# The mixing stage of a fused layer: rings of four, an unrolled schedule, and normalisation on ScalarE

### What is the reference?

```python
mixed = g_a * u_a + g_b * u_b                        # 2048 x 1024, from the stage before
mix = mixed @ w_o                                    # w_o is 1024 x 1024
x = layer_norm(DN_ALPHA * x + g1 * mix, ln1_g, ln1_b)
h = layer_norm(x) * (1.0 + sc2) + sh2
logits = h @ w_router + b_router                     # 32 experts
```

### What was edited?

R = 4 buffers instead of two for the tiles `x`, `r`, `x1`, `xn` and the small statistics. The loops are written out by tile instead of in a rolled loop of two. SyncE loads the first token tile ahead of `w_o`, and the parameters behind it, and `x` has semaphores of its own. PE waits for `w_o` block by block in the first half of the first tile. Both normalisations move from one DVE operation each to an ACT operation with bias and scale, for which DVE computes a bias of one column. The order and the lags of the jobs on each engine are new. The semaphore names and GpSimd's `shift` and `store`, which change their indices alone, are cut.

```diff
@@ -1364,153 +1364,193 @@
         def pair(name, shape, dt=F32):
             return [sb(f"{name}{i}", shape, dt) for i in range(2)]
         mt, mt_hi, mt_lo = pair("m", [P, KD, P]), pair("m_hi", [P, KD, P], F32R), pair("m_lo", [P, KD, P], F32R)
-        xt, r, x1, xn = pair("x", [P, D]), pair("r", [P, D]), pair("x1", [P, D]), pair("xn", [P, D])
-        st, mv, sd, rs = pair("st", [P, 2, 6]), pair("mv", [P, 2]), pair("sd", [P, 1]), pair("rs", [P, 1])
-        st2, mv2, sd2, rs2 = pair("st2", [P, 2, 6]), pair("mv2", [P, 2]), pair("sd2", [P, 1]), pair("rs2", [P, 1])
+        R = 4
+
+        def ring(name, shape, dt=F32):
+            return [sb(f"{name}{i}", shape, dt) for i in range(R)]
+        xt, r, x1, xn = ring("x", [P, D]), ring("r", [P, D]), ring("x1", [P, D]), ring("xn", [P, D])
+        st, mv, sd, rs, nb = ring("st", [P, 2, 6]), ring("mv", [P, 2]), ring("sd", [P, 1]), ring("rs", [P, 1]), ring("nb", [P, 1])
+        st2, mv2, sd2, rs2, nb2 = ring("st2", [P, 2, 6]), ring("mv2", [P, 2]), ring("sd2", [P, 1]), ring("rs2", [P, 1]), ring("nb2", [P, 1])
...
             @block.sync
             def _(sp):
-                for k in range(KD):
+                def load_wo(k):
                     wait(sp, wo_split, k - NWO + 1)
                     apart(sp, S)
                     sp.dma_start(wo[k % NWO][:], A["w_o"][k * P:(k + 1) * P, :]).then_inc(wo_in[k % NWO], 16)
 
-                def params():
-                    sp.dma_start(wr[:], A["w_router_t"].rearrange("p (k n) -> p k n", k=KD)).then_inc(par_in, 16)
-                    for dst, name in ((br, "b_router"), (lg, "ln1_g"), (lb, "ln1_b")):
-                        sp.dma_start(dst[:], A[name][0].partition_broadcast(P)).then_inc(par_in, 16)
-                    for dst, i in ((g1, ADA_G1), (sh2, ADA_SH2), (sc2, ADA_SC2)):
-                        sp.dma_start(dst[:], S.ada_d[0, i * D:(i + 1) * D].partition_broadcast(P)).then_inc(par_in, 16)
-
-                def load(q, s):
-                    t = 2 * q + s
-                    wait(sp, summed, t - 1)
+                def load_m(t):
+                    wait(sp, m_split, t - 1)
                     apart(sp, S)
-                    sp.dma_start(mt[s][:], S.mixin_d[:, bass.ds(t * P, P)].rearrange("(k p) t -> p k t", p=P)).then_inc(t_in[s], 16)
-                    sp.dma_start(xt[s][:], A["x"][bass.ds(t * P, P), :]).then_inc(t_in[s], 16)
-                    if isinstance(q, int) and t == 0:
-                        params()
-                pipeline(sp, TT, 2, [(0, load)])
+                    sp.dma_start(mt[t % 2][:], S.mixin_d[:, t * P:(t + 1) * P].rearrange("(k p) t -> p k t", p=P)).then_inc(t_in[t % 2], 16)
+
+                def load_x(t):
+                    wait(sp, summed, t - R + 1)
+                    apart(sp, S)
+                    sp.dma_start(xt[t % R][:], A["x"][t * P:(t + 1) * P, :]).then_inc(x_in[t % R], 16)
+
+                load_m(0)
+                for k in range(NWO):
+                    load_wo(k)
+                sp.dma_start(g1[:], S.ada_d[0, ADA_G1 * D:(ADA_G1 + 1) * D].partition_broadcast(P)).then_inc(par_in, 16)
+                load_x(0)
+                for k in range(NWO, KD):
+                    load_wo(k)
+                load_m(1)
+                sp.dma_start(wr[:], A["w_router_t"].rearrange("p (k n) -> p k n", k=KD)).then_inc(par_in, 16)
+                for dst, name in ((lg, "ln1_g"), (lb, "ln1_b"), (br, "b_router")):
+                    sp.dma_start(dst[:], A[name][0].partition_broadcast(P)).then_inc(par_in, 16)
+                for dst, i in ((sc2, ADA_SC2), (sh2, ADA_SH2)):
+                    sp.dma_start(dst[:], S.ada_d[0, i * D:(i + 1) * D].partition_broadcast(P)).then_inc(par_in, 16)
+                load_x(1)
+                for t in range(2, TT):
+                    load_m(t)
+                    load_x(t)
 
...
-                def affine(q, s):
-                    t = 2 * q + s
+                def affine(t):
+                    s = t % R
                     pool.wait_ge(normed, t + 1)
-                    wait(pool, x1_out[s], 16 * q)
-                    wait(pool, stats2, t - 1)
-                    wait(pool, xn_ready, t - 1)
+                    wait(pool, x1_out[s], 16 * (t // R))
+                    wait(pool, stats2, t - R + 1)
+                    wait(pool, xn_ready, t - R + 1)
                     pool.tensor_tensor(x1[s][:], r[s][:], lg[:], ALU.mult).then_inc(scaled, 1)
...
-                    pool.wait_ge(h_out[s], 8 * TT)
+                for t in range(TT + 1):
+                    if t < TT:
+                        affine(t)
+                    if t > 0:
+                        shift(t - 1)
+                        store(t - 1)
+                for s in range(R):
+                    pool.wait_ge(x1_out[s], 16 * TT // R)
+                    pool.wait_ge(h_out[s], 16 * TT // R)
 
...
             @block.scalar
             def _(act):
+                def round_m(t):
+                    act.wait_ge(t_in[t % 2], 16 * (t // 2 + 1))
+                    wait(act, mixed, t - 1)
+                    act.copy(mt_hi[t % 2][:], mt[t % 2][:]).then_inc(m_rounded, 1)
+
+                def norm1(t):
+                    s = t % R
+                    act.wait_ge(stats, t + 1)
+                    act.activation(sd[s][:], mv[s][:, 1:2], ACT.Sqrt, bias=S.eps[:]).then_inc(root1, 1)
+                    act.wait_ge(shifted1, t + 1)
+                    act.activation(r[s][:], r[s][:], ACT.Identity, bias=nb[s][:], scale=rs[s][:]).then_inc(normed, 1)
+
+                def norm2(t):
+                    s = t % R
+                    act.wait_ge(stats2, t + 1)
+                    act.activation(sd2[s][:], mv2[s][:, 1:2], ACT.Sqrt, bias=S.eps[:]).then_inc(root2, 1)
+                    act.wait_ge(shifted2, t + 1)
+                    wait(act, h_out[s], 16 * (t // R))
+                    wait(act, turned, t - R + 1)
+                    act.activation(xn[s][:], x1[s][:], ACT.Identity, bias=nb2[s][:], scale=rs2[s][:]).then_inc(xn_ready, 1)
+
+                def keep_h(t):
+                    act.wait_ge(turned, t + 1)
+                    wait(act, routed, t - 1)
+                    act.copy(hT[t % 2][:], psT[:]).then_inc(h_kept, 1)
+                round_m(0)
                 for k in range(KD):
                     act.wait_ge(wo_in[k % NWO], 16 * (k // NWO + 1))
                     act.copy(wo_hi[:, k, :], wo[k % NWO][:]).then_inc(wo_rounded, 1)
-
-                def round_m(q, s):
-                    t = 2 * q + s
-                    act.wait_ge(t_in[s], 32 * (q + 1))
-                    wait(act, mixed, t - 1)
-                    act.copy(mt_hi[s][:], mt[s][:]).then_inc(m_rounded, 1)
-
-                def first_root(q, s):
-                    act.wait_ge(stats, 2 * q + s + 1)
-                    act.activation(sd[s][:], mv[s][:, 1:2], ACT.Sqrt, bias=S.eps[:]).then_inc(root1, 1)
-
-                def second_root(q, s):
-                    act.wait_ge(stats2, 2 * q + s + 1)
-                    act.activation(sd2[s][:], mv2[s][:, 1:2], ACT.Sqrt, bias=S.eps[:]).then_inc(root2, 1)
-
-                def keep_h(q, s):
-                    t = 2 * q + s
-                    act.wait_ge(turned, t + 1)
-                    wait(act, routed, t - 1)
-                    act.copy(hT[s][:], psT[:]).then_inc(h_kept, 1)
-                pipeline(act, TT, 2, [(0, round_m), (1, first_root), (2, second_root), (3, keep_h)])
+                for t in range(TT + 4):
+                    if t >= 4:
+                        keep_h(t - 4)
+                    if 0 < t < TT:
+                        round_m(t)
+                    if 1 <= t <= TT:
+                        norm1(t - 1)
+                    if 2 <= t <= TT + 1:
+                        norm2(t - 2)
 
             @block.tensor
             def _(pe):
-                def mix(q, s):
-                    t = 2 * q + s
+                def mix(t):
+                    s = t % 2
                     pe.wait_ge(m_split, t + 1)
                     wait(pe, gated, t - 1)
                     for half in range(2):
                         cols = slice(half * BANK, (half + 1) * BANK)
-                        last = product(pe, psM[s][:, cols], [lambda k, x=x: x[:, k, :] for x in (mt_hi[s], mt_lo[s])],
-                                       [lambda k, x=x: x[:, k, cols] for x in (wo_hi, wo_lo)], KD)
+                        for k in range(KD):
+                            if t == 0 and half == 0:
+                                pe.wait_ge(wo_split, k + 1)
+                            for n, (x, w) in enumerate(((mt_hi, wo_hi), (mt_hi, wo_lo), (mt_lo, wo_hi))):
+                                last = pe.matmul(psM[s][:, cols], x[s][:, k, :], w[:, k, cols], start=(k == 0 and n == 0),
+                                                 stop=(k == KD - 1 and n == 2))
                     last.then_inc(mixed, 1)
 
-                def turn(q, s):
-                    t = 2 * q + s
```

(130 more changed lines are left out.)

### What did one profiled run look like?

How to read it: one execution, slowest core, us unless ns; L and a number is a source line. 1 busy time by engine, 2 the same in 40 slices (tenths; PEclk the granted TensorE clock), 3 DMA queues, 4 the chain that set the end, 5 groups by cost and what they waited for, 6 DMA issues and landing times. The chain is left out here.

```text
span 6305.8 us, 79736 instructions
## 1 busy us (share of the span) xinstructions
PE 5966.7 (95%) x27832; PEld 4756.6 (75%) x27832; DVE 4372.7 (69%) x3390; ACT 3128.3 (50%) x2805; POOL 1220.4 (19%) x888
## 2 busy tenths in 40 slices
PE   7899999998999979997869999999999999999996
PEld 2688888886777757776748888888888888888861
DVE  3333300224566655555779999999999999999975
ACT  4222211003444443331127777777777777777751
POOL 2000000002334321113631111111111112111112
PEclk9999999999999999998879999999999999999985
DMA  5321211113444445544338533317485579132623
GB/s 218 112 74 70 80 70 70 43 50 112 134 139 133 134 162 177 177 164 138 123 150 324 193 129 116 116 39 263 137 323 170 203 301 364 33 116 90 229 61 133
DMA packets 296819, 925.35 MB, mean 147 GB/s; under 512 B 25457, under 2 KB 162929, under 8 KB 260113
## 3 DMA queue, kind: packets, MB, share of 16 engines
q1 hardware_dynamic: 206930, 693.20, 29.8%
q0 software_dynamic: 42144, 188.53, 10.5%
q10 hardware_dynamic: 47616, 41.95, 2.0%
HBM read 745.06 MB, written 178.54 MB: 146 GB/s over the span
## 5 line engine op out<-in xcount | busy, mean ns | idle before, releaser
L1922 DVE TENSOR_TENSOR moe_w_lo<-moe_w_gu,moe_w_hi 128x2048 fp32r<-128x2048 f32 x664 | 1476.4, 2286 | 3.0 <-ACT moe_w_hi L1878 3.0
L1878 ACT CAST moe_w_hi<-moe_w_gu 128x2048 fp32r<-128x2048 f32 x664 | 1269.3, 1912 | 387.3 <-PE moe_ps_gu L1824 196.0
L1928 DVE TENSOR_TENSOR moe_w_lo<-moe_w_dn,moe_w_hi 128x2048 fp32r<-128x2048 f32 x328 | 743.3, 2288 | 32.6 <-ACT moe_w_hi L1885 32.6
L1885 ACT CAST moe_w_hi<-moe_w_dn 128x2048 fp32r<-128x2048 f32 x328 | 628.1, 1915 | 262.6 <-PE moe_ps_gu L1824 262.6
L1824 PE MATMUL moe_ps_gu<-moe_w_hi,moe_hT_hi 128*128 128x512 f32 x2656 | 719.9, 393 | 12.3 <-DVE moe_w_lo L1922 12.3
L167 PE MATMUL prj_ps_p<-h_hi,prj_w_hi 128*128 128x512 f32 x1792 | 698.3, 390 | 15.6 <-DVE prj_w_lo L526 15.6
L1824 PE MATMUL moe_ps_gu<-moe_w_lo,moe_hT_hi 128*128 128x512 f32 x2656 | 711.5, 390 | 0.0
L1824 PE MATMUL moe_ps_gu<-moe_w_hi,moe_hT_lo 128*128 128x512 f32 x2656 | 711.1, 390 | 0.0
L167 PE MATMUL prj_ps_p<-h_lo,prj_w_hi 128*128 128x512 f32 x1792 | 698.1, 390 | 0.0
L167 PE MATMUL prj_ps_p<-h_hi,prj_w_lo 128*128 128x512 f32 x1792 | 697.9, 389 | 0.0
L1824 PEld LDWEIGHTS moe_ps_gu<-moe_w_lo,moe_hT_hi 128*128 128x128 f32 x2656 | 499.7, 188 | 104.4
(11 more groups left out here) (309 smaller groups left out, 9860.6 us busy)
## 6 DMA issues: line engine op xcount, KB each, us to landing
moe_w_gu<-in_w_gu_t SPq DMA_DIRECT2D x128, 2048.0 KB, 11.1
moe_w_dn<-in_w_down_t SPq DMA_DIRECT2D x64, 2048.0 KB, 9.6
rows_scratch<-prj_out POOLq DMA_DIRECT2D x48, 1024.0 KB, 4.3
brn_w<-in_w_branch_t SPq DMA_DIRECT2D x64, 768.0 KB, 6.6
prj_w<-in_w_in_t SPq DMA_DIRECT2D x80, 512.0 KB, 4.3
moe_b_gu<-b_gu_scratch SPq DMA_DIRECT2D x32, 1024.0 KB, 8.7
rows_scratch<-ssd_out ACTq DMA_DIRECT2D x96, 256.0 KB, 2.9
nin_w<-in_w_ada_t POOLq DMA_DIRECT2D x8, 2048.0 KB, 9.6
```

What stands on the lines that cost most here:

```text
L1878: act.copy(w_hi[n % NB][:], raw(w_gu, n)).then_inc(gu_hi, 1)
L1885: act.copy(w_hi[(GU + n) % NB][:], raw(w_dn, n)).then_inc(dn_hi, 1)
L1922: dve.tensor_tensor(w_lo[n % NB][:], raw(w_gu, n), w_hi[n % NB][:].bitcast(F32), ALU.subtract).then_inc(gu_lo, 1)
L1928: dve.tensor_tensor(w_lo[b][:], raw(w_dn, n), w_hi[b][:].bitcast(F32), ALU.subtract).then_inc(dn_lo, 1)
```

### What were the times without the change?

| what | value |
|---|---|
| time, median of 3 | 6309.36 us (6308.56 to 6312.15) |
| profiled execution | 6307.81 us, span 6305.8 us |
| busy over the span | PE 95%, DVE 69%, ACT 50%, POOL 19% |
| last matmul of the stage before starts | 2857.93 us |
| first and last matmul of the mixing product start | 2889.44 us, 3115.06 us |
| last matmuls of two mixing products, eight tiles apart, start | 3002.51 us, 3115.06 us |
| eight transposes of a turn; eight router products (16 matmuls) | 1.07 us; 1.87 us |
| first and last block of `w_o` split by DVE (start) | 2872.16 us, 2885.15 us |
| last logits of the stage written | 3144.13 us |

### What was predicted before the run?

TensorE was taken to bound the stage's steady part (busy 147.97 of 150 us). Terms 43 + 20 - 6 - 6 - 3 + 4 gave +52 us; with a little off the clock's term, 6357 us, range 6335 to 6375.

### Did it help?

Slower: a run takes 0.77% more time than it did.

The changed kernel takes 6358.9 us (median of 4 runs, 6351.15 to 6363.7) against 6308.96 us (median of 4, 6307.57 to 6312.15): the ratio is 1.0077, 95% interval 1.0061 to 1.0093. The profiled execution took 6363.7 us, the longest of the four, with a span of 6362.1 us.

The account below looks back on a forecast made before the run.

Parts of the forecast that it names:

- The standing still: TensorE, after each turn from tile 4 on: waits about 3.5 us for copy, rounding and split; twelve tiles, +43 us.
- The slow clock: TensorE behind the twelve gaps: clock falls to 0.50, about 2.5 us longer each if most do this; +20 us (0 to 30).
- The start: First product: starts some 14 us earlier but waits for blocks of w_o, leaving half the first tile; -6 us.
- The early gap of 3.72 us and its slow clock: A gap in the kernel before, with clock 0.50 after it, goes away; -6 us.
- One turn and one route (the product with the router) fewer before the last product: TensorE before the last product: one turn and route fewer; -3 us.
- The tail: Stage end: rescale(13) and tile 11's logits come before the last residual, and the ScalarE form adds a small operation; +4 us.
- the move of the two normalisations to ScalarE: VectorE to ScalarE: frees an engine that does not set the pace; no term in the sum.
- The strongest case for the other side: ScalarE's rounding gets ahead of the turn, no twelve stalls, only start and early-gap gains: 6298 us; chance of faster 0.04.

### Why was the prediction right?

The forecast was 6357 us, 6335 to 6375, and slower; measured were 6358.9 us, a ratio of 1.0077 (1.0061 to 1.0093).

The main cause is the new order of two jobs on ScalarE. In each step it now copies the tile that TensorE has just turned (keep_h, of the tile four steps back) before it rounds the token tile of this step (round_m). TensorE does the turn directly before the product that needs the rounded tile, so copy, rounding and VectorE's split, 3.31 us, lie between turn and product in each of twelve tiles, and the clock falls to half behind every one of these gaps. With these two jobs exchanged and everything else of the change kept, the kernel took 6300.8 us, 58 us less. With them exchanged in the kernel before and nothing else changed, that one took 6381.0 instead of 6307.5 us. The order makes gaps of 3.3 to 3.4 us in either kernel, with two buffers as with four.

The forecast came within 2 us, and part of that is luck, as the misses cancel. The terms of the sum, one by one:

- **The standing still, forecast +43 us.** The forecast was twelve times 3.5 us from a copy and from the time between the start of a rounding and the first matmul (twelve times 3.5 are 42, not 43). The gaps were twelve times 3.31 us, 39.7 us. The forecast added the copy's whole 1.0 us, while the rounding starts 0.91 us after the copy does, and from there to the matmul it took 2.36 instead of 2.45 us.
- **The slow clock, forecast +20 us.** It was read from one gap of 3.72 us in the kernel before, behind which the clock was 0.50, and a little was taken off it. After the change all twelve gaps did this, and 107 matmuls of the twelve products took 0.43 instead of 0.23 us to the next start. With the gaps filled by matmuls that nobody reads, the clock stayed at 1.00 and a tile took 17.36 instead of 19.46 us: 2.1 us times twelve are 25 us. So the 60 us that the twelve tiles grew by are 25 of clock and about 34 of waiting (17.36 against 14.53 us with ScalarE's order put back, times twelve).
- **The start, forecast -6 us.** The first product ended 38 us after the stage before, instead of 45: -7 us. It began 14 us earlier but stood for 4.2 us at the fifth block of w_o, whose transfer is asked for only when the first block is split (2881.56 us) and after those of g1 and x; the block's rounding waited for it until 2888.67 us.
- **The early gap of 3.72 us and its slow clock, forecast -6 us.** From the first product's end to that of tile 3 it is 34.9 us instead of 41.6: -7 us, of which 1 us is the turn of the next term.
- **One turn and one route (the product with the router) fewer before the last product, forecast -3 us.** There are 12 turns and 11 routes instead of 13 and 12; at 1.07 and 1.87 us they make 2.9 us. The route lies within the twelve tiles.
- **Put at nothing in the sum: small waits of the kernel before among the twelve tiles.** Over ten of these tiles it took 14.31 us each, against 14.07 us over eight steady ones. These some 2 us go as well: 39.7 and 25 us less 1.9 for the route and 2 for them come near the 60.2 us measured.
- **The tail, forecast +4 us.** It grew by 3.2 us. VectorE's residual step of the last tile began 3 us behind the end of the last product (3170.95 against 3167.96 us), after a route's logits and a rescaling that VectorE now does first; before, it began at once.
- **What was seen too simply.** The prediction had the move of the two normalisations to ScalarE as neutral, for it frees an engine that does not set the pace. With ScalarE rounding first and VectorE splitting before it writes logits, and the rest of the change kept, a tile still takes 14.48 us, more than the kernel before (14.31 us over the same ten tiles, 14.07 over eight steady ones), and a gap of some 0.45 us stays before nearly every product. In that trace the rounding of the next tile stands on ScalarE behind the second normalisation, and this waits for an operation of one column on VectorE that took 1.67 us. The move looks like a small cost, a few us in all; this is read from the trace, and the move was not tried alone.

The rest of the change is worth a little: with both orders put right it took 6298.5 us, a ratio of 0.9986 (0.9976 to 0.9995) to the kernel before. In the profiles the gain is all at the start: to the end of tile 3's product the stage is some 15 us shorter, while the twelve tiles behind it take 2.7 us and the tail 3.2 us longer. Which part of the change gains how much at the start was not tried. The strongest case for the other side (the rounding gets ahead of the turn after all) had 6298 us as its time; the condition didn't hold, but with the rounding put ahead of the copy the kernel took 6300.8 us, so its price was about right.

### What carries over to other kernels?

When the jobs of a software pipeline are put in a new order, follow one tile through all engines. Ask of every job what it waits for, and whether the engine that ends this wait will at once need the job that comes next in the list. Deeper rings did not help here against an order within an engine: put the job that feeds the bottleneck first and the job that clears up behind it second. A wait of 3.3 us on TensorE had to be priced with the slow clock behind it, here 2.1 us more each time. Where the wait was kept and filled with matmuls that nobody reads, the kernel got back 28.8 of the 50 us.

### What did the runs show of the hardware?

- The clock did not follow the length of a gap alone. In the kernel before, a gap of 0.66 us, which began at 2988.4 us behind router products of 32 columns, had slow transposes (1.29 instead of 1.07 us) behind it and then six matmuls that took 0.43 us to the next start; the granted clock from 2990 to 3004 us was 0.88. Eleven gaps of 0.51 us in the changed kernel with ScalarE's order put back left it at 1.00. There the gap of 2.10 us before tile 4 had, behind three faster matmuls, seven of 0.43 us; with VectorE's order put right too, the gap there was 2.05 us and no matmul behind it was slow.
- Behind the twelve equal gaps of 3.31 us the slow stretch was not equally long: 5, 9, 12, 13, 6, 10, 12, 5, 9, 12, 5 and 9 matmuls of 0.43 us, rising and falling back.
- The same operation of one column on VectorE, with two SBUF inputs, took 0.16 us in the first normalisation, with GpSimd idle, and 1.67 us in the second, while GpSimd multiplied a tile; it ended when the multiplication did (3002.08 and 3002.05 us, both orders put right). A reciprocal of one column, with one input, took 0.16 us beside the same multiplication. The residual add, of two SBUF tiles, took 2.37 us when it overlapped a GpSimd addition, against 1.22 us without one. The Trainium skill, "GPSIMD Engine Reference", section "1. Specifications", says that GpSimd shares its SBUF interfaces with VectorE and that VectorE instructions with two SBUF inputs contend with it; both slowed operations here have two, and the trace agrees.
